# Convolution taps of the decoded tokens on ScalarE, and prompt steps of two channel tiles in turn

### Which function is being tuned?

```
def causal_dwconv(a, left, w, b):          # left: 30 earlier rows (zeros for the prompt, a state for each sample)
    full = concatenate([left, a], axis=1)
    y = depthwise_conv(full, w)            # y[t, c] = sum over k of full[t + k, c] * w[k, c], k = 0..30
    return y + b, full[:, -30:]

z = n @ w_in                               # 1024 -> u | v | a | gate, 512 columns each
v = layer_norm(v);  out_a = spatial_gate(u, v, w_s, b_s)
c, conv_state = causal_dwconv(a * sigmoid(gate), left, conv_w, conv_b)
out_b = silu(layer_norm(c))
o = concatenate([out_a, out_b]) @ w_out;   h = h + rms_norm(o)
k, v = rms_norm(mem) @ w_k, rms_norm(mem) @ w_v      # memory keys and values, 256 x 1024 each
```

### What was edited?

The sample columns of a tile no longer go through the chain of taps. ScalarE scales the window of each tap 1 to 30 by its weight into a buffer of 31 x 64 columns, VectorE writes tap 0 with the offset there, and one VectorE sum over the taps gives the 64 columns; two such buffers serve the four tiles in turn. The prompt steps of tiles 0 and 1 alternate tap by tap, then those of tiles 2 and 3. What VectorE does beside the taps is placed at other taps. Of the value jobs, four instead of six run ahead of the channel sums, and four instead of two behind them; `memT` moves to another region to make room for the buffers.

```diff
@@ -120,9 +120,9 @@
     pl.job_run("u2", 1)
     pl.job_run("u3", 1)
     pl.job_run("k4", 4)
-    pl.job_run("v0", 6)
+    pl.job_run("v0", 4)
     pl.use("cmean", "sg0", "sg1", "cvar", "sg2", "sg3")
-    pl.job_run("v6", 2)
+    pl.job_run("v4", 4)
     pl.use("ktok0", "ktok1")
     pl.job_run("out", 8)
     pl.use("post2", "vtok0", "vtok1", "glup", "glus", "pre3")
...
@@ -219,16 +220,18 @@
         rm = views("region_mid", [("mid", [P, PARTS, KT, T], PDT)],
                    [("prob", [P, 2, HEADS, MEM], F32), ("k3", [P, MT, D], F32), ("qs", [P, KT, 2, 4 * 40], F32)],
 
-                   [("spare0", [P, 4, T], F32), ("lng", [P, SGW], F32), ("lnb", [P, SGW], F32), ("straw", [120, 2, CW], F32),
-                    ("spare1", [P, 8 * T - 2 * SGW - 2 * CW], F32), ("memT", [P, KT, MEM], F32)])
+                   [("taps0", [P, TAPS, NB * DEC], F32), ("spare0", [P, 4 * T - TAPS * NB * DEC], F32),
+                    ("lng", [P, SGW], F32), ("lnb", [P, SGW], F32), ("straw", [120, 2, CW], F32),
+                    ("taps1", [P, TAPS, NB * DEC], F32), ("spare1", [P, 8 * T - 2 * SGW - 2 * CW - TAPS * NB * DEC], F32)])
         rf = views("region_f", [("f", [P, KT, T], F32)],
                    [("ps", [P, MT, 2, HEADS, 4 * 40], F32)],
                    [("wsr", [P, 4, P], F32), ("graw", [84, P], F32), ("cwraw", [TAPS, CW], F32)])
         rt = views("region_t", [("sq", [P, 2, T], F32), ("sil", [P, 2, T], F32)],
                    [("psm", [P, 2, MEM], F32), ("os", [P, 2, MEM], F32)])
         nb, n, pT, kts, vx, vT, ktok = (ra[k] for k in ("nb", "n", "pT", "kts", "vx", "vT", "ktok"))
-        mid, prob, k3, qs, memT = rm["mid"], rm["prob"], rm["k3"], rm["qs"], rm["memT"]
+        mid, prob, k3, qs = rm["mid"], rm["prob"], rm["k3"], rm["qs"]
         lng, lnb, straw = rm["lng"], rm["lnb"], rm["straw"]
+        taps = (rm["taps0"], rm["taps1"])
         f, ps, wsr, graw, cwraw = (rf[k] for k in ("f", "ps", "wsr", "graw", "cwraw"))
         xin, memraw, sv, glu, kring, ytok = (ra[k] for k in ("xin", "memraw", "sv", "glu", "kring", "ytok"))
         sq, sil, psm, os_ = (rt[k] for k in ("sq", "sil", "psm", "os"))
...
@@ -435,6 +440,13 @@
         def pair_count(name, g, b):
 
             return 14 * STAGE[name] - 2 + g // 2 + 1 + b * (GROUPS // 2)
+
+        def sample_window(ct, k):
+
+            return glu[:, ct, GLU_S:GLU_W].rearrange("p (b k) -> p b k", b=NB)[:, :, k:k + DEC]
+
+        def tap_of(ct, k):
+            return taps[ct % 2][:, k, :].rearrange("p (b k) -> p b k", b=NB)
 
         def a11_of(s):
             return raw[:, s % RAW, k1, 0:P]
...
@@ -968,9 +980,26 @@
                     src = aux(f"state{r}")[:, 0, ct * P:ct * P + 120].rearrange("p (b k) -> p b k", b=4)
                     ins = nc.scalar.activation(dst, src, ACT.Copy)
                 free_aux(ins, f"state{r}")
+            def scale_windows(ct, first, last):
+
+                if first == 1:
+                    wait_use_freed(act, pl.base[f"glu{ct // 2}"][1] + 2 + ct % 2)
+                    if ct == 0:
+                        wait_freed(act, "state0")
+                        wait_freed(act, "state1")
+                    if ct >= 2:
+                        act.wait_ge(taps_added, ct - 1)
+                for k in range(first, last):
+                    ins = nc.scalar.activation(tap_of(ct, k), sample_window(ct, k), ACT.Copy, scale=convw[:, ct, k:k + 1])
+                if last == TAPS:
+                    ins.then_inc(taps_scaled, 1)
+
             gates("glu1", 0, ACT.Sigmoid)
+            scale_windows(0, 1, 16)
             for e in range(2):
                 prepare(two_behind(pl.base["glu1"][0] + 2 + e))
+                scale_windows(e, 16 if e == 0 else 1, TAPS if e == 0 else 16)
+            scale_windows(1, 16, TAPS)
 
             wait_aux(act, "rcol")
             ins = nc.scalar.activation(rc[:, 0:4].unsqueeze(2), aux("rcol")[:, 0, :].rearrange("p (t c) -> p t c", c=P)[:, :, 0:1],
@@ -998,6 +1027,7 @@
                 if t == 1:
                     for e in range(2):
                         copy_job("k2", e, kT[:, 2 + e], MEM)
+                scale_windows(2 + t // 2, 1 if t % 2 == 0 else 16, 16 if t % 2 == 0 else TAPS)
             prepare(pl.base["u0"][0] + 2)
             v_turned(3)
             prepare(pl.base["u1"][0] + 2)
@@ -1015,7 +1045,7 @@
             nc.scalar.activation(vrs[0:64, 4:5], bag[0:64, 9:10], ACT.Sqrt, bias=epst[0:64, 0:1]).then_inc(sv_rt, 1)
             for t in range(1, 4):
                 copy_job("k4", t, kT[:, 4 + t], MEM)
-            for t in range(6):
+            for t in range(4):
                 copy_job("v0", t, vT[:, t], MEM)
 
             for t in range(CT):
@@ -1033,13 +1063,15 @@
                 nc.scalar.activation(mid[:, 0, t], sil[:, t % 2], ACT.Copy).then_inc(mid_hi, 1)
             root_spread("cvar")
             for t in range(2):
-                copy_job("v6", t, vT[:, 6 + t], MEM)
+                copy_job("v4", t, vT[:, 4 + t], MEM)
             for t in range(CT):
                 act.wait_ge(cn_ready, t + 1)
                 nc.scalar.activation(f[:, 4 + t], f[:, 4 + t], ACT.Silu, scale=clg[t], bias=clb[t]).then_inc(act_b, 1)
             for t in range(CT):
                 act.wait_ge(act_b, t + 1)
                 nc.scalar.activation(mid[:, 0, 4 + t], f[:, 4 + t], ACT.Copy).then_inc(mid_hi, 1)
+            for t in range(2, 4):
+                copy_job("v4", t, vT[:, 4 + t], MEM)
             def rows_turned(name, rows):
 
                 for t in range(MT):
@@ -1510,25 +1542,36 @@
                 for e in range(2):
                     scale_gate(f"glu{g}", e)
 
-            def conv(ct, beside, first=0, last=TAPS):
-
-                wait_use_freed(dve, pl.base[f"glu{ct // 2}"][1] + 2 + ct % 2)
-                samples = glu[:, ct, GLU_S:GLU_W].rearrange("p (b k) -> p b k", b=NB)
-                for k in range(first, last):
+            def conv(pair, beside):
+
+
+                for e in range(2):
+                    wait_use_freed(dve, pl.base[f"glu{pair}"][1] + 2 + e)
+                for k in range(TAPS):
                     for step in beside.get(k, ()):
                         step()
-                    done = 2 * (ct * TAPS + k)
-                    w = convw[:, ct, k:k + 1]
-                    ps_ = [(f[:, 4 + ct, 0:SEQ], glu[:, ct, k:k + SEQ]),
-                           (f[:, 4 + ct, SEQ:T].rearrange("p (b k) -> p b k", b=NB), samples[:, :, k:k + DEC])]
-                    for e, (dst, src) in enumerate(ps_):
+                    done = 2 * (pair * TAPS + k)
+                    for e in range(2):
+                        ct = 2 * pair + e
+                        w = convw[:, ct, k:k + 1]
+                        dst, src = f[:, 4 + ct, 0:SEQ], glu[:, ct, k:k + SEQ]
                         if k == 0:
                             V.tensor_scalar(dst, src, w, convb[ct], ALU.mult, ALU.add).then_inc(conv_step, 1)
+                            if pair:
+                                dve.wait_ge(taps_added, ct - 1)
+                            V.tensor_scalar(tap_of(ct, 0), sample_window(ct, 0), w, convb[ct], ALU.mult, ALU.add)
                         else:
-
                             dve.wait_ge(conv_step, done - 2 + e + 1)
                             V.scalar_tensor_tensor(out=dst, in0=src, scalar=w, in1=dst, op0=ALU.mult, op1=ALU.add)\
                                 .then_inc(conv_step, 1)
+
+            def add_windows(ct):
+
+                def step():
+                    dve.wait_ge(taps_scaled, ct + 1)
+                    V.tensor_reduce(f[:, 4 + ct, SEQ:T], taps[ct % 2][:, :, :].rearrange("p k n -> p n k"), AX_X, ALU.add)\
+                        .then_inc(taps_added, 1)
+                return step
 
             def after(name, i=0):
 
@@ -1550,29 +1593,33 @@
             wait_freed(dve, "state1")
             dve.wait_ge(glu_zero, 1)
             wait_freed(dve, "convw")
-            conv(0, {3: [lambda: glu_gate(1, 0)], 11: [lambda: glu_gate(1, 1)], 15: [lambda: scale_gates(1)],
-                     19: [lambda: glu_value(1, 0)], 27: [lambda: glu_value(1, 1)]})
-            conv(1, {7: [after("sv0")], 14: [after("sv1")], 29: [after("sv2")]})
-            conv(2, {5: [after("sv3")], 12: [take_u(0)], 19: [take_u(1)], 26: [take_u(2)]})
-            conv(3, {2: [take_u(3)]}, 0, 6)
-
-            wait_freed(dve, "vt3")
-            for i in range(TT):
-                m = token_tile(i)[1]
-                V.bn_stats(bst[0:m, 6 * i:6 * i + 6], sv[0:m, i]).then_inc(sv_st, 1)
-            for i in range(TT):
-                m = token_tile(i)[1]
-                dve.wait_ge(sv_st, i + 1)
-                V.bn_aggr(bag[0:m, 2 * i:2 * i + 2], bst[0:m, 6 * i:6 * i + 6]).then_inc(sv_mv, 1)
-            dve.wait_ge(sv_rt, 1)
-            V.reciprocal(vrs[:, 0:4], vrs[:, 0:4])
-            V.reciprocal(vrs[0:64, 4:5], vrs[0:64, 4:5]).then_inc(sv_rs, 1)
-            dve.wait_ge(sv_rs, 1)
-            for i in range(TT):
```

(52 more changed lines are left out.)

### What did one profiled run look like?

How to read it: one execution, slowest core, us unless ns; L and a number is a source line. 1 busy time by engine, 2 the same in 40 slices (tenths; PEclk the granted TensorE clock), 3 DMA queues, 4 the chain that set the end, 5 groups by cost and what they waited for, 6 DMA issues and landing times.

```text
span 1718.4 us, 28425 instructions
## 1 busy us (share of the span) xinstructions
PE 1612.5 (94%) x11770; PEld 1555.7 (91%) x11770; DVE 1040.2 (61%) x1426; ACT 671.0 (39%) x1084; POOL 203.8 (12%) x179
## 2 busy tenths in 40 slices
PE   7899999999999979997989989789999999999997
PEld 6899999999999969996879749689999999999996
DVE  4773674575377467999444432686357547646744
ACT  5451453354155343221543333445235325424531
POOL 2020220121021000004010010002012012102200
PEclk9999999999999989998989999899999999999997
DMA  4232322233233222223233541122323223322321
GB/s 144 74 98 74 91 87 94 78 96 98 75 99 100 97 82 74 99 76 105 98 116 135 173 170 50 50 74 75 98 75 99 99 73 94 105 74 75 99 75 55
DMA packets 137904, 159.16 MB, mean 93 GB/s; under 512 B 3198, under 2 KB 130770, under 8 KB 137769
## 3 DMA queue, kind: packets, MB, share of 16 engines
q1 hardware_dynamic: 131648, 136.06, 24.9%
q0 software_dynamic: 6032, 21.19, 3.5%
q10 hardware_dynamic: 96, 0.02, 0.0%
HBM read 152.22 MB, written 5.40 MB: 92 GB/s over the span
## 4 chain that ended last, share of the span: by engine, by line
PE 80%; DVE 14%; ACT 3%; issue 1%; DMA 1%; POOL 0%; ACTq 0%; DVEq 0%; POOLq 0%
PE slot L1708 38%; PE slot L1832 36%; DVE f L1530 6%; DVE wp L1162 2%; PE slot L1752 1%; ACT wp L664 1%; DVE f L1198 1%; PE slot L1766 1%; PE slot L2055 1%; PE slot L2074 1%; DVE h L1202 1%; DVE f L1242 1%; DVE folded L1177 1%; DMA kring<-in_cache_mem_v_dram 0%; PE slot L1736 0%
## 5 line engine op out<-in xcount | busy, mean ns | idle before, releaser
L1832 PE MATMUL slot<-nb,wu 128*128 128x288 f32 x4704 | 632.8, 295 | 11.0 <-issue 6.3
L1832 PEld LDWEIGHTS slot<-nb,wu 128*128 128x128 f32 x4704 | 628.4, 188 | 13.2 <-issue 8.5
L1708 PE MATMUL slot<-mid,wp 128*128 128x288 f32 x4224 | 580.2, 298 | 28.6 <-DVE wp L1162 15.1
L1708 PEld LDWEIGHTS slot<-mid,wp 128*128 128x128 f32 x4224 | 570.9, 191 | 35.0 <-issue 25.9
L664 ACT ACTIVATE wp<-raw 128x1024 fp32r<-128x1024 f32 x120 | 127.0, 1058 | 388.1 <-PE slot L1708 371.3
L1162 DVE TENSOR_TENSOR wp<-raw,wp 128x1024 fp32r<-128x1024 f32 x120 | 147.0, 1225 | 130.4 <-ACT wp L664 130.4
L581 POOL TENSOR_TENSOR raw<-raw,q 128x512 f32<-128x512 f32 x56 | 80.3, 1433 | 865.6 <-DVE wu L1298 553.0
L1708 PE MATMUL slot<-n,wp 128*128 128x288 f32 x1152 | 167.9, 307 | 13.1 <-DVE n L1184 10.8
L1708 PEld LDWEIGHTS slot<-n,wp 128*128 128x128 f32 x1152 | 162.1, 197 | 17.8 <-issue 13.6
L1426 DVE TENSOR_TENSOR f<-slot,f 128x576 f32<-128x576 f32 x48 | 36.3, 756 | 134.6 <-PE slot L1708 134.6
L1530 DVE SCALAR_TENSOR_TENSOR f<-glu,convw,f 128x512 f32<-128x512 f32 x240 | 111.7, 543 | 0.0
(11 more groups left out here) (236 smaller groups left out, 1383.1 us busy)
## 6 DMA issues: line engine op xcount, KB each, us to landing
raw<-in_ffn_w_gate_dram SPq DMA_DIRECT2D x32, 1024.0 KB, 5.4
raw<-in_ffn_w_up_dram SPq DMA_DIRECT2D x32, 1024.0 KB, 5.4
raw<-in_ffn_w_down_dram SPq DMA_DIRECT2D x32, 1024.0 KB, 4.9
raw<-in_mix_w_in_dram SPq DMA_DIRECT2D x8, 1024.0 KB, 5.1
kring<-in_cache_mem_k_dram POOLq DMA_DIRECT2D x6, 1024.0 KB, 5.4
kring<-in_cache_mem_v_dram POOLq DMA_DIRECT2D x6, 1024.0 KB, 5.6
raw<-in_xattn_w_k_dram SPq DMA_DIRECT2D x4, 1024.0 KB, 4.9
raw<-in_xattn_w_v_dram SPq DMA_DIRECT2D x4, 1024.0 KB, 4.9
```

Of the source, the lines that this page charges most:

```text
L1708: ins = pe.matmul(slot(u)[:, half, 0:HALF], wp[:, J % 2, wi, kt], X(xi, kt, half), start=kt == 0 and k == 0, stop=kt == KT - 1 and k == le ...
L1832: ins = pe.matmul(dst[:, 0:HALF], wu[:, p, wi, kt], nb[:, p, xi, kt], start=start and kt == 0 and k == 0, stop=kt == KH - 1 and k == len(P ...
```

### How fast was the old version?

| | before |
|---|---|
| time, median of 3 | 1721.12 us (1720.32 to 1721.32) |
| profiled execution: its time, its span | 1720.17 us, 1718.4 us |
| mean granted clock of TensorE | 0.967 |
| TensorE busy | 1612.5 us (94%) |
| VectorE busy | 1040.2 us (61%) |
| ScalarE busy | 671.0 us (39%) |
| GpSimd busy | 203.8 us (12%) |

### What did the forecast say?

VectorE was taken to set the pace: 29.5 us saved, 10 us added, its work about 20 us less. The mean ending 16 us earlier, minus 2 us for moved jobs, gave 14 us: 1721 to 1707 us, range 1701 to 1715.

### Faster or slower?

About level: a run takes 0.41% less time than it did.

| | before | after |
|---|---|---|
| time, median of 5 | 1721.12 us (1720.32 to 1722.49) | 1715.16 us (1710.88 to 1716.24) |
| ratio to before | | 0.9959, 95% interval 0.9945 to 0.9974 |
| profiled execution: its time, its span | 1720.17 us, 1718.4 us | 1716.24 us, 1714.5 us |
| VectorE busy, ScalarE busy | 1040.2 us, 671.0 us | 1027.0 us, 699.8 us |
| TensorE's wait for the last tap | 10.3 us | 7.6 us |

A forecast was written before the change was run, and what follows sets the result against it.

The forecast's parts named there:

- the two moved jobs fill time behind the variance: Value jobs behind the variance: they fill time while ScalarE and VectorE finish the convolution's half, giving back about 2 us.
- a prompt step waits for the previous one of its tile: VectorE's convolution taps: only a 64-column step stands between dependent prompt steps; one lasts 746 ns against 0.70 us busy.
- a sum over 31 x 64 elements takes 2.3 us: VectorE's four added sums over taps: about 2.3 us each; with four small steps, 10 us added.
- a step in turn takes 0.62 us: VectorE's prompt steps, another tile's step between: 0.62 us each, 124 taps about 77 us instead of 106.5, saving 29.5 us.
- GpSimd's slowdown stays: Last 25 taps, beside GpSimd's work on the normalised rows: the slowdown, 1.14 us a tap against 0.86 us, remains.
- VectorE waits about 3 us for TensorE's u tiles: VectorE in the convolution: it will now wait about 3 us for TensorE's u tiles.
- the mean ends 16 us earlier: Channel mean after the last convolution step: it should end about 16 us earlier.
- ScalarE has room for the 120 scalings: ScalarE in the convolution stage: mostly idle, it takes 120 small scalings, about 28 us at 240 ns each.
- The way to a slower kernel that I named: ScalarE's scaling batches delay eight jobs' weight copies 2 us each, sums run slowly beside GpSimd: 1726 us; slower, chance 0.06.

### Why was the prediction right in direction and wrong in size?

The forecast was 14 us less, 1707 us in a range of 1701 to 1715 us; the change measured 1715.16 us, 6.0 us less, just outside the range. Faster was right, and for the reason given: VectorE's end of the convolution set the start of the last channel sums, and that end came earlier (794.3 instead of 805.7 us). The main cause of the small gain is the move of two value jobs behind the channel sums: it left TensorE idle for 7.6 us ahead of the sums and put 7.0 us of its work behind them, where there was nothing to fill. With the jobs left where they were and the rest of the change kept, the kernel took 1705.4 us.

- **That the two moved jobs fill time behind the variance and so give back only about 2 us: this step failed, and it is the largest miss.** There was little time to fill: the only wait for the last mid tile was 1.4 us. Nor was there a need to move them: with the two jobs ahead of the sums, TensorE still waited 0.8 us for the last tap, and the sums started at the same time. With the change as it was, the lead of 9.5 us at the end of the sums shrank to 3.2 us at the output projection. In the kernel before, moving the two jobs alone cost 4.3 us (ratio 1.0025, interval 1.0016 to 1.0035). In the change, putting them back gave ratio 0.9922 (0.9891 to 0.9952) instead of 0.9959 (0.9945 to 0.9974). Those two intervals overlap a little, and the runs come from different chips. The traces show it more closely. Counted from the weight copy that opens the stage (at 642.43 us before, 645.00 us after, 644.34 us with the jobs put back), the point behind the first 24 products of the output projection comes 8.4 us earlier with the jobs put back, 7.0 us of it the two jobs (15.01 against 8.03 us) and 2.0 us the channel sums, which ran at half the clock after the idle time (4.21 against 2.22 us).
- **That a prompt step waits for the previous one of its tile, so that two tiles in turn save 0.24 us a tap: wrong as a cause.** With two tiles in turn and the samples still in the chain, a tap of a tile cost the same 0.86 us as before, 0.66 us for its prompt step and 0.20 us for its sample step. I had read the 746 ns duration against 0.70 us of busy time for each 576-column operation as a wait. But the same row gives 752 ns as the duration of those operations: durations of neighbours overlap, and the spacing of starts is what a step costs. The turn still matters, but only together with the other half: with the samples on ScalarE and the tiles one after another a step cost 0.79 us, with the turn 0.66 us, and without the turn the kernel took 1724.7 us (ratio 1.0033).
- **That a sum over 31 x 64 elements takes 2.3 us: mis-sized, 3.63 us, four times.** At the rate of the rows it was taken from (0.70 us for 576 columns) it would be 2.4 us; but it reads each column's taps at a distance of 64 elements. With the taps side by side the sum took 2.21 us, and the kernel 1708.2 us (0.9934, 0.9913 to 0.9956). The Trainium skill, Vector Engine (DVE) Microarchitecture Reference, section 5.2, says that a port reads at full rate only in runs of at least two adjacent 4-byte words that start on an 8-byte boundary. For a two-source operation with one source hopping 4 KiB at every element, that section of the Trainium skill gives 1.73 ns a column, against 1.05 ns in a row. This case's trace agrees in direction and about in size, with hops of 256 bytes: 1.83 against 1.11 ns an element.
- **That a step in turn takes 0.62 us: 0.66 us.** With the two misses above, VectorE's taps away from GpSimd's work went from 106 us to 120 x 0.66 + 4 x 0.46 + 14.2 + 0.9 = 96 us: 10 us saved where I had 20 us.
- **That GpSimd's slowdown stays: it shrank by 4 us.** Before, 7.1 us were lost over the last 25 taps (28.56 - 25 x 0.86). After, 3.1 us were lost, over four steps (5.76 - 4 x 0.66). Six more steps ran beside GpSimd's work at their full rate (3.98 us), while one addition of GpSimd took 5.32 us instead of 1.3 us. The 10 us and the 4 us are the 14 us by which the taps end earlier, counted from the start of the stage.
- **That VectorE waits about 3 us for TensorE's u tiles:** no such wait is in the trace.
- **That the mean ends 16 us earlier:** 9.5 us by the profile, 12 us counted from the start of the stage. Two tiles' sums instead of one now follow the last tap, and after the idle time they run at a granted clock of 0.50: 4.21 us. With the jobs put back the clock was 1.00 and the same sums took 2.22 us. Before, one tile's sums took 2.29 us, also at 0.50.
- **That ScalarE has room for the 120 scalings: right.** They took 29.9 us (28 us forecast), and TensorE waited 0.5 us for split weights in the stage. The way to a slower kernel that I named, weight copies held up behind batches of scalings, did not happen.

With the jobs left in place the gain was 14.4 us, very near the 14 us forecast. That is luck: too much was saved on VectorE (20 us for 10 us), GpSimd's smaller slowdown and the missing wait for the u tiles made up most of that, and the forecast's 2 us for the jobs do not belong in a kernel that leaves them in place.

What stays open: whether the 2.6 us by which the stage starts later in the profile after is chance alone, as the kernel before was profiled once. It is also open why GpSimd's work slows VectorE's steps in one stretch (1.44 us instead of 0.66 us) and is itself slowed in another (one addition of 5.32 us instead of 1.3 us).

### What carries over to other kernels?

When work is moved off the engine that ends last, find which engine will end last then. Jobs that only fill time belong in front of the join (the point where one engine waits for the other) while TensorE still waits there, and behind it only as far as a wait is shown behind it: here 1.4 us of wait for 7 us of jobs. An idle stretch ahead of the join can cost a second time, here 2.0 us for sums at half the clock. Cost a chained instruction by the spacing of starts (0.66 us here), not by its duration (0.75 us), and test "it waits for its predecessor" against what stands between them. Lay a buffer out for the one instruction that reads all of it, here 1.4 us a sum for 0.5 us in all on the writing side.

### What did the runs show of the hardware that I had not expected?

A step that depends on the one directly before it costs 0.13 us more than one whose predecessor lies further back (0.79 against 0.66 us). A 64-column step of 0.20 us between two dependent ones hides that whole: 0.86 us a tap, with or without another tile's steps between.

VectorE and GpSimd slow each other in more than one way. With the samples in the chain and two tiles in turn, VectorE kept its 0.86 us a tap, and one GpSimd addition took 14.93 us where its like take 1.3 us. The timeline of GpSimd in that kernel:

```profile
782.34 1.32 POOL L619 TENSOR_TENSOR sv<-sv,lnb 128x512 f32<-128x512 f32 x1
783.63 1.45 POOL L617 TENSOR_TENSOR sv<-sv,lng 128x512 f32<-128x512 f32 x1
785.15 14.93 POOL L619 TENSOR_TENSOR sv<-sv,lnb 128x512 f32<-128x512 f32 x1
800.05 1.26 POOL L617 TENSOR_TENSOR sv<-sv,lng 128x512 f32<-128x512 f32 x1
```

TensorE then waited 3.4 us for GpSimd's rows. In the change an addition of GpSimd that began beside six steps took 5.32 us while the steps kept their 0.66 us (3.98 us for six), and four later steps were the ones to stretch, to 1.44 us. The Trainium skill, SBUF — State Buffer, section "SBUF: two separate sides", describes a port pair that the two share as a lock held for a whole instruction, so that the loser blocks. That GpSimd's addition stands still while VectorE's steps run is in line with that. That it stood for about 17 taps of VectorE (14.93 us at 0.86 us a tap), and not for one instruction, is left open by the runs: which of the two loses, and for how long, changed here from one kernel to the next, and no run shows what decides it.
